# VectorE substitutes 32x32 blocks in four parts, the inverse keeps one level on TensorE, and rotary, q-k products and scores stand later

**Profiler page.** One profiled execution on the slowest core, in us unless ns is written; L12 is line 12 of the kernel. 1 busy time (PEld: TensorE's weight loads), 2 busy tenths in 40 slices (PEclk: granted clock), 3 DMA queues, 4 the chain that ended last, 5 costly groups with the idle time before them and its releaser, 6 DMA issues.

```text
span 2243.7 us, 29247 instructions
## 1 busy us (share of the span) xinstructions
PE 2217.5 (99%) x11476; PEld 1859.5 (83%) x11476; DVE 1006.5 (45%) x1422; ACT 839.7 (37%) x1483; POOL 73.9 (3%) x104
## 2 busy tenths in 40 slices
PE   7999999999999999999999999999999999999998
PEld 7888888788888888888888888887888888888887
DVE  3434324594536443442253433246934355344323
ACT  5323214655533532331252322155554325223211
POOL 0000000010000100000000000010000001000000
PEclk9999999999999999999999999999999999999999
DMA  4232222332123332222232232223311242332232
GB/s 163 94 97 95 98 95 84 130 85 67 57 76 121 107 111 98 98 94 97 82 113 94 93 103 94 99 87 116 92 58 66 79 147 87 102 102 94 94 99 80
DMA packets 71127, 215.84 MB, mean 96 GB/s; under 512 B 18928, under 2 KB 19440, under 8 KB 70256
## 3 DMA queue, kind: packets, MB, share of 16 engines
q1 hardware_dynamic: 69008, 201.82, 27.4%
q0 software_dynamic: 2016, 12.58, 1.5%
HBM read 206.77 MB, written 7.60 MB: 96 GB/s over the span
## 4 chain that ended last, share of the span: by engine, by line
PE 71%; DVE 3%; ACT 1%; DMA 1%; issue 1%; POOL 0%; SPq 0%; DVEq 0%; ACTq 0%
PE ps L510 15%; PE ps L512 15%; PE ps L511 15%; PE ps L558 6%; PE ps L557 6%; PE ps L559 6%; DMA raw<-in_wstream_dram 1%; DVE wlo L1277 1%; PE ps L774 1%; PE ps L719 1%; PE ps L522 0%; DVE tmp L1461 0%; PE ps L795 0%; PE ps L785 0%; ACT whi L897 0%
## 5 line engine op out<-in xcount | busy, mean ns | idle before, releaser
L1277 DVE TENSOR_TENSOR wlo<-raw,whi 128x1024 fp32r<-128x1024 f32 (+1 forms) x376 | 455.9, 1213 | 891.4 <-ACT whi L897 881.6
L510 PE MATMUL ps<-uhi,whi 128*128 128x512 f32 (+1 forms) x2208 | 828.1, 375 | 7.0 <-DVE attnT L1511 3.4
L512 PE MATMUL ps<-uhi,wlo 128*128 128x512 f32 (+1 forms) x2208 | 819.9, 371 | 0.0
L511 PE MATMUL ps<-ulo,whi 128*128 128x512 f32 (+1 forms) x2208 | 819.8, 371 | 0.0
L897 ACT ACTIVATE whi<-raw 128x1024 fp32r<-128x1024 f32 (+1 forms) x372 | 390.4, 1049 | 936.8 <-PE ps L512 547.9
L510 PEld LDWEIGHTS ps<-uhi,whi 128*128 128x128 f32 x2208 | 417.3, 189 | 82.7 <-issue 10.0
L512 PEld LDWEIGHTS ps<-uhi,wlo 128*128 128x128 f32 x2208 | 417.0, 189 | 71.5
L511 PEld LDWEIGHTS ps<-ulo,whi 128*128 128x128 f32 x2208 | 417.4, 189 | 70.0
L557 PE MATMUL ps<-whi,hhi 128*128 128x512 f32 x704 | 274.4, 390 | 0.0
L559 PE MATMUL ps<-whi,hlo 128*128 128x512 f32 x704 | 273.9, 389 | 0.0
L558 PE MATMUL ps<-wlo,hhi 128*128 128x512 f32 x704 | 273.9, 389 | 0.0
(11 more groups left out here) (215 smaller groups left out, 1587.3 us busy)
## 6 DMA issues: line engine op xcount, KB each, us to landing
raw<-in_wstream_dram SPq DMA_DIRECT2D x368, 512.0 KB, 3.4
x_home<-x POOLq DMA_DIRECT2D x4, 1024.0 KB, 4.2
x<-x_home POOLq DMA_DIRECT2D x2, 2048.0 KB, 8.4
gain<-in_gp_dram POOLq DMA_DIRECT2D x6, 512.0 KB, 6.4
x<-in_x_dram SPq DMA_DIRECT2D x4, 512.0 KB, 8.5
raw<-in_wstream_dram SPq DMA_DIRECT2D x8, 256.0 KB, 3.6
out_dram<-x SPq DMA_DIRECT2D x8, 256.0 KB, 2.0
rcs<-in_rope_dram POOLq DMA_DIRECT2D x2, 512.0 KB, 3.9
```

What stands on the lines that cost most here:

```text
L510: pe.matmul(o, lh, bhi, start=first, stop=False)
L511: pe.matmul(o, lh, blo, start=False, stop=False)
L512: return pe.matmul(o, ll, bhi, start=False, stop=last)
L1277: dve.tensor_tensor(wlo[:, s, 0:cols], raw[:, s % RAWS, 0:cols], whi[:, s, 0:cols].bitcast(f32), ALU.subtract) \
```

**Timings so far.**

- time before, median of 3: 2244.12 us (2244.02 to 2245.47)
- the profiled execution: time, span: 2245.52 us, 2243.7 us
- PE (TensorE) busy: 2217.5 us, 99%
- DVE (VectorE) busy: 1006.5 us, 45%
- ACT (ScalarE) busy: 839.7 us, 37%
- POOL (GpSimd) busy: 73.9 us, 3%
- granted clock of PE: 0.999

**Computes.**

```
def gated_delta_rule(q, k, v, g, beta):
    ...
    decay = jnp.exp(jnp.where(causal, gc[..., :, None] - gc[..., None, :], -jnp.inf))
    ...
    lower = jnp.where(strict, jnp.einsum('bnhid,bnhjd->bnhij', k_beta, kc) * decay, 0.0)
    a_mat = jnp.eye(CHUNK, dtype=jnp.float32) + lower
    rhs = jnp.concatenate([v_beta, k_beta * jnp.exp(gc)[..., None]], axis=-1)
    sol = lax.linalg.triangular_solve(a_mat, rhs, left_side=True, lower=True, unit_diagonal=True)
    ...
    attn_qk = jnp.einsum('bnhid,bnhjd->bnhij', qc, kc) * decay

def swa_sink_branch(q, k, v, sinks, cos, sin):
    ...
    qh = apply_rope(q.reshape(b, s, SWA_Q_HEADS, SWA_HEAD_DIM), cos, sin)
    kh = apply_rope(k.reshape(b, s, SWA_KV_HEADS, SWA_HEAD_DIM), cos, sin)
    ...
    scores = jnp.einsum('bnqkgd,bnjkd->bnkgqj', qb, kb) * SWA_HEAD_DIM ** -0.5
```

**Change tried.** The substitution works on the 32x32 diagonal blocks: each partition holds 16 of the 32 columns (SC) of one of the 64 blocks, of 32 rows (SB), and 31 rounds of two operations take the place of 15. The rounds are dealt out over the steps of chunks 14 to 17. Level 4 of the products is gone, with its Cs and Pm. The blocks leave for DRAM and return two chunks later, and `zb`, the rotary steps, the q-k products (which take banks 6 and 4 in the place of 2 and 3), the q transposes and the attention scores stand later. The products of `off`, `vx` and `zx` are written so that the two column halves of the array take part, in turn or with half of the columns each; the copies out of PSUM follow.

```diff
@@ -70,11 +70,11 @@
 K_I64, K_TRI64, K_M01 = K_S64, K_S64 + 64, K_S64 + 128
 K_I8 = K_S64 + 192
 K_LEV = K_I8 + 8
-LEVELS = (4, 5)
+LEVELS = (5,)
 TOP = LEVELS[-1]
 K_UP, K_BLK = K_LEV + 64 * len(LEVELS), K_LEV + 64 * len(LEVELS) + 64
 NCONST = K_BLK + 64
-SB = 16
+SB, SC = 32, 16
 
 
 def mix_steps():
...
@@ -91,27 +91,26 @@
     s[11] = [("evac", 8), ("evac", 9), ("evac", 10), ("evac", 11), ("silu", 7), ("kk", 2), ("kk", 3), ("conv", 8)]
     s[12] = [("conv", 9), ("silu", 8)]
     s[13] = [("conv", 10), ("silu", 9)]
-    s[14] = [("conv", 11), ("silu", 10), ("solve",)]
-    s[15] = [("evac", 12), ("evac", 13), ("evac", 14), ("evac", 15), ("silu", 11), ("swap", 0), ("swap", 1)]
-    s[16] = [("vtr", 0), ("swap", 2), ("rope", 0), ("rope", 1)]
-    s[17] = [("vtr", 1), ("swap", 3), ("zb",), ("rope", 2), ("rope", 3), ("vtr", 2)]
-    s[18] = [("qk", 0), ("qk", 1), ("vtr", 3)]
-    s[19] = [("evac", 16), ("evac", 17), ("swap", 4), ("invp", 0, 4), ("invp", 1, 4), ("rope", 4)]
-    s[20] = [("kmask",), ("vwin", 0), ("invd", 0, 4), ("qtr", 0), ("invd", 1, 4)]
-    s[21] = [("invp", 0, 5), ("vwin", 1), ("invp", 1, 5), ("qtr", 1), ("qk", 2), ("amask",)]
-    s[22] = [("invd", 0, 5), ("invd", 1, 5), ("sc", 0)]
+    s[14] = [("conv", 11), ("silu", 10), ("solve", 0)]
+    s[15] = [("evac", 12), ("evac", 13), ("evac", 14), ("evac", 15), ("silu", 11), ("swap", 0), ("swap", 1), ("solve", 1)]
+    s[16] = [("vtr", 0), ("swap", 2), ("solve", 2)]
+    s[17] = [("vtr", 1), ("swap", 3), ("solve", 3), ("vtr", 2)]
+    s[18] = [("rope", 0), ("rope", 1), ("vtr", 3)]
+    s[19] = [("evac", 16), ("evac", 17), ("swap", 4), ("zb",), ("qk", 0), ("qk", 1)]
+    s[20] = [("vwin", 0), ("rope", 2), ("rope", 3)]
+    s[21] = [("invp", 0, 5), ("vwin", 1), ("invp", 1, 5), ("rope", 4), ("kmask",), ("qtr", 0), ("qk", 2)]
+    s[22] = [("invd", 0, 5), ("invd", 1, 5)]
     s[23] = [("evac", i) for i in range(18, 22)] + [("zcp",), ("vx", 0), ("vx", 1)]
-    s[22].insert(0, ("qtr", 2))
-    s[23].insert(4, ("qtr", 3))
-    s[24] = [("zx", 0), ("zx", 1), ("lq",)]
-    s[25] = [("qk", 3), ("wt", 0), ("wt", 1)]
+    s[22].insert(0, ("qtr", 1))
+    s[23].insert(4, ("qtr", 2))
+    s[24] = [("qtr", 3), ("zx", 0), ("zx", 1), ("amask",)]
+    s[25] = [("qk", 3), ("lq",), ("wt", 0), ("wt", 1)]
     s[26] = [("wt", 2), ("wt", 3)]
     for n in range(NCH):
-        if n:
-            s[22 + n].append(("sc", n))
-        s[23 + n].insert(0, ("scn", n))
-        s[24 + n].append(("pt", n))
-        s[25 + n].append(("pv", n))
+        s[23 + n].append(("sc", n))
+        s[24 + n].insert(0, ("scn", n))
+        s[25 + n].append(("pt", n))
+        s[26 + n].append(("pv", n))
     for t in range(TT):
         s[25 + 3 * t].append(("sv", t))
         s[26 + 3 * t].append(("so", t))
...
@@ -152,7 +151,7 @@
     if k == "kk":
         return ((7, 4, 6, 5)[x],)
     if k == "qk":
-        return ((2, 3, 7, 5)[x],)
+        return ((6, 4, 7, 5)[x],)
     if k == "invp":
         return (4,) if x == 0 else (6,)
     if k == "zx":
...
@@ -270,9 +269,9 @@
         vn = at("vn", [P, H, P], 50 * kb)
         Cs = at("Cs", [P, 16, CH], 52 * kb)
         Pm = at("Pm", [P, 16, CH], 56 * kb)
-        tri = at("tri", [P, SB, SB], 57 * kb)
-        sol = at("sol", [P, SB * (SB + 1)], 58 * kb)
-        prod = at("prod", [P, 64], 59.25 * kb)
+        tri = at("tri", [P, SB, SB], 148 * kb)
+        sol = at("sol", [P, SB * SC + SC], 52 * kb)
+        prod = at("prod", [P, SC * SC], 58 * kb)
         blk = at("blk", [P, 16, SB], 56 * kb)
         Zf = at("Zf", [P, 16, P], 52 * kb)
         NN = at("NN", [P, 16, P], 60 * kb)
...
@@ -303,8 +302,8 @@
             return ps[p0:p1, b * SEQ + lo:b * SEQ + lo + n]
 
         x_home = nc.dram_tensor("x_home", [P, TT, D], f32).ap()
-        dg_home = nc.dram_tensor("dg_home", [P, SB * (P + 1)], f32).ap()
-        sol_home = nc.dram_tensor("sol_home", [16, 8, SB, SB], f32).ap()
+        dg_home = nc.dram_tensor("dg_home", [CH, SB * (P + 1)], f32).ap()
+        sol_home = nc.dram_tensor("sol_home", [2, 16, 4, SB, SC], f32).ap()
 
         def sem(name, per, grant=0):
             return Signal(ctx.enter_context(nc.semaphore(name)), per, grant)
...
@@ -415,6 +414,18 @@
 
             return tmp[:, (2, 3, 4, 5, 2)[i], :]
 
+        def column_tile(b, c):
+
+            return bank(b, (c % 8) // 2 * CH, CH, CH * (c % 2), CH * (c % 2) + CH)
+
+        def column_tiles(b, a):
+
+            return bank(b, 0, 4 * CH, CH * a, CH * a + CH).rearrange("p (n c) -> p n c", c=CH)
+
+        def every_other(v, i, a):
+
+            return v[:, 8 * i:8 * i + 8, :].rearrange("p (n o) c -> p n o c", o=2)[:, :, a, :]
+
         def many(v, n):
 
             return v.rearrange("p (a c) -> p a c", a=1).to_broadcast([P, n, 64])
...
@@ -478,19 +489,22 @@
                         for t in range(TT):
                             b = banks_of(("kk", t))[0]
                             sp.wait_ge(misc_out[b].h, misc_out[b].at(L, USE[("kk", t), b] + 1))
-                        rows = dg_home.rearrange("(c n) r -> c (n r)", n=8)[:, 0:P * P].rearrange("c (p k) -> p c k", k=P)
+                        rows = dg_home.rearrange("(c n) r -> c (n r)", n=4)[:, 0:P * P].rearrange("c (p k) -> p c k", k=P)
                         for a in range(2):
                             h = slice(CH * a, CH * a + CH)
                             sp.dma_start(rows[h, :, h], NN[h, :, 0:CH]).then_inc(dg_out.h, 16)
                     elif j == 13:
                         sp.wait_ge(dg_out.h, dg_out.at(L, 32))
-                        sp.dma_start(tri[:, :, :], dg_home[:, 0:SB * P].rearrange("q (i k) -> q i k", k=P)[:, :, 0:SB]).then_inc(tri_in.h, 16)
-                    elif j == 16:
+                        for a in range(2):
+                            sp.dma_start(tri[CH * a:CH * a + CH, :, :], dg_home[:, 0:SB * P].rearrange("q (i k) -> q i k", k=P)[:, :, 0:SB]) \
+                              .then_inc(tri_in.h, 16)
+                    elif j == 18:
                         sp.wait_ge(sol_done.h, sol_done.at(L, 1))
-                        sp.dma_start(sol_home.rearrange("c n i j -> (c n) (i j)"), sol[:, 0:SB * SB]).then_inc(sol_out.h, 16)
-                    elif j == 17:
+                        sp.dma_start(sol_home.rearrange("a c n i j -> (a c n) (i j)"), sol[:, 0:SB * SC]).then_inc(sol_out.h, 16)
+                    elif j == 19:
                         sp.wait_ge(sol_out.h, sol_out.at(L, 16))
-                        sp.dma_start(blk[:, :, :], sol_home.rearrange("c n i j -> (n i) c j")).then_inc(blk_in.h, 16)
+                        for a in range(2):
+                            sp.dma_start(blk[:, :, SC * a:SC * a + SC], sol_home[a].rearrange("c n i j -> (n i) c j")).then_inc(blk_in.h, 16)
                 ffn(L, 1)
             for t in range(TT):
                 for half in range(2):
...
@@ -671,11 +685,13 @@
                                              Cs[q, 8 * i:8 * i + 8, :], start=True, stop=True)
                         done(last, 6 + i)
                     elif k == "off":
-                        i = step[1]
+                        i, n = step[1], SEQ // 2
                         use(L, step, 4 + i)
                         pe.wait_ge(gs01_done.h, gs01_done.at(L, 1))
-                        done(pe.matmul(bank(4 + i, 0, SEQ, 0, CH), con[:, K_STRICT:K_STRICT + CH], Cs01[:, 8 * i:8 * i + 8, :],
-                                       start=True, stop=True), 4 + i)
+                        for a in range(2):
+                            last = pe.matmul(bank(4 + i, n * a, n, CH * a, CH * a + CH), con[:, K_STRICT:K_STRICT + CH],
+                                             Cs01[:, 8 * i + 4 * a:8 * i + 4 * a + 4, :], start=True, stop=True)
+                        done(last, 4 + i)
                     elif k == "qtr":
                         t = step[1]
                         use(L, step, 5)
...
@@ -743,7 +759,7 @@
                             got(("invd", i, TOP), b)
                         free_of_waits()
                         for c in range(8 * i, 8 * i + 8):
-                            last = pe.matmul(bank(6 + i, (c % 8) * CH, CH, CH, P), NN[0:CH, c, CH:P], Zt[0:CH, c, :], start=True, stop=True)
+                            last = pe.matmul(column_tile(6 + i, c), NN[0:CH, c, CH:P], Zt[0:CH, c, :], start=True, stop=True)
                         done(last, 6 + i)
                     elif k == "zx":
                         i, b = step[1], banks_of(step)[0]
@@ -751,7 +767,7 @@
                         got(("vx", i), 6 + i)
                         free_of_waits()
                         for c in range(8 * i, 8 * i + 8):
-                            last = pe.matmul(bank(b, (c % 8) * CH, CH, 0, CH), NN[CH:P, c, CH:P], Z[CH:P, c, :], start=True, stop=True)
+                            last = pe.matmul(column_tile(b, c), NN[CH:P, c, CH:P], Z[CH:P, c, :], start=True, stop=True)
                         done(last, b)
                     elif k == "wt":
```

(52 more changed lines are left out.)

**Estimate beforehand.** The prediction took TensorE, busy 99% of the span, as the bound. Per layer, 6 us lost to waits less 10.5 us gained, over two layers, gave 2 x (6 - 10.5) = -9 us: 2235 us, range 2226 to 2247 us.

**Effect.** The kernel now needs 0.64% more time.

| | before | after |
|---|---|---|
| time, median | 2244.07 us | 2260.15 us (2257.93 to 2261.55) |
| ratio | | 1.0064, 95% interval 1.0052 to 1.0076 |
| span of the profiled execution | 2243.7 us | 2256.1 us |
| PE busy | 2217.5 us | 2207.0 us |
| PE not busy | 26.2 us | 49.1 us |

The account below looks back on a forecast made before the run.

Parts of the forecast that it names:

- The price of the substitution: On VectorE: 62 operations with 9,550 elements, 11.8 + 9.6 = 21.4 us a layer against 7.1.
- alternate column halves: On TensorE: products with NN and their second product save about 4 us, the split decay product 2 us.
- Dropping level 4 of the inverse: On TensorE, over both layers: removed products worth 4.5 + 4.55 + 5.9 us, about 15 us.
- 8 us of waits a layer: On TensorE: 8 us of waits a layer against 2.3 before the change, so 6 us lost.
- chunk 19: VectorE's split of this weight chunk comes about 1 us late for TensorE.
- chunk 20: VectorE's split of this weight chunk comes 2 to 3 us late for TensorE.
- the returning blocks: The solved blocks return just after chunk 21, costing 2 to 3 us.
- PSUM bank 5: The later rotary step keeps this bank from the second query transpose, 0 to 4 us.
- The prediction's way to a slower kernel: Late blocks and key rotary bring waits to 15 us a layer, about 2249 us; chance of slower 0.16.

**Why the prediction was wrong.**

The prediction was 2235 us, faster; the kernel took 2260.15 us, slower by 0.64%. In what follows a chunk is one piece of the weight stream, numbered within the mixer; its split on VectorE makes the low part that TensorE's products need, and a big product is one of 512 columns.

**The cause.** The longer substitution on VectorE makes TensorE wait, and in the mixer these waits, with the lower clock behind them, are worth more than the matmuls it saves. TensorE waited 13.7 and 14.0 us in the two mixers, where it waited 2.2 and 2.3 us before, and 22 and 18 more big products ran at half clock, which is 4.3 and 3.5 us; saved were 9.3 us a mixer. These make 6.5 and 5.9 us of the 8.2 and 6.6 us by which the mixers grew. The longest wait, 9.1 and 9.9 us, came about through two in-order queues behind VectorE, and with ScalarE's queue alone in another order 13.6 of the 16.1 us were gone. With half of the rounds left out and the two queues behind them put in order, the kernel took 2228.67 us, 17.6 us below the kernel before; its traces leave about 1 us a mixer for the rest of the change (the later rotary, q-k products and scores).

**What held.** The price of the substitution was forecast at 21.4 us a layer from 0.19 us for each operation and 1 ns for each element; its four parts took 5.1 + 7.0 + 6.1 + 3.6 = 21.8 us. An operation on 16 elements took 0.17 us and one on 256 took 0.42 us. The Trainium skill, in "VectorE: DVE Perf Modes", section "The TRN2 errata", says that VectorE pays a fixed cost for each instruction whatever its size; by that rule the trace agrees. That the work would be faster in alternate column halves held as well: 64 ns a product became 36 ns, and the products with two column halves alone, put into the kernel before, brought 3.8 us. The Trainium skill, in "TensorE: Matmul & The Clock Gate", Part 3, says that small matmuls at different tile positions run at the same time; the trace agrees, with 4.1 us of busy time that became 2.3 us.

**A smaller miss: the saving.** Dropping level 4 of the inverse was forecast at 15 us of TensorE time and all together at 21 us; the groups show 13.3 us and 18.6 us. The forecast priced the products of Pm with Z that go at their share, 5.9 of 8.8 us, but the 64 of 192 that stay take 4.4 us, so that 4.4 us were saved. The column halves were taken for 6 us and gave 5.3 us of busy time.

**The step that failed: the waits.** The prediction laid out 8 us of waits a layer: 1 us for chunk 19, 2 to 3 us for chunk 20, 2 to 3 us for the returning blocks and 0 to 4 us for PSUM bank 5, which the rotary keeps. They were 14 us, and two things were wrong in it.

First, it asked only when VectorE's splits would be done. Taken together that was forecast well: 3 to 4 us for chunks 19 and 20, and TensorE waited 3.5 us (3.1 us in layer 1), all of it at chunk 19, after which it was free at 507.4 us and chunk 20's split was done at 507.1 us. But TensorE stood until 516.57 us, 9.1 us (9.9 us in layer 1), for a bank. ScalarE copies sk, a result of the projection, out of it only after it has rounded chunk 22; the load of chunk 22 needs the buffer that the split of chunk 20 frees; and in SyncE's queue this load stood behind a store that waited for the last round. The delay of one split on VectorE so became a load of 3.9 us (511.01 to the rounding at 514.88), a rounding of 1.06 us and a copy, all in a row. With the copy put ahead of the rounding alone the kernel took 2248.32 us, 2.5 us above before; with the store and the fetch behind it put one chunk later alone 2250.56 us, 4.8 us above. Both pieces are therefore shown. The same ScalarE queue held TensorE before the change, too, for 0.27 us in layer 0:

```profile
506.84 0.47 PE L510 MATMUL ps<-uhi,whi 128*128 128x512 f32 x1 [0.27 <-ACT sk L1041]
```

The row is small, but it named the edge that became the longest wait. The Trainium skill, in "TensorE: Matmul & The Clock Gate", section "Architectural detail: the array is 16× 32×32, not 1× 128×128", calls ScalarE and VectorE strict FIFOs; the trace agrees, as the copy started within 0.1 us of the rounding's end though TensorE had written its data some 10 us earlier.

Second, the terms were not where the forecast put them. The wait for chunk 19 was 3.5 us and not 1: the q-k products that had stood in front of it were moved behind it, and they take 2.0 us at the full clock, so TensorE came for it sooner (read from the order of the steps; no run put them back). For bank 5 and for the returned blocks no wait was recorded in this kernel; with the copy of sk put first, 2.4 us a layer came up at the inverse's first product.

**A term that was missing: the clock.** The prediction priced waits at their own length. After the wait of 3.47 us the granted clock in the next 10 us was 0.71, and the big products started every 0.43 us in the place of 0.23. Over both mixers the big products alone lost 7.8 us by this.

**Only order, or also amount?** With all 31 rounds of the substitution, but its second to fourth part each behind the next split and both queues in order, no split was late, and still the kernel took 2251.98 us: TensorE waited 8.4 and 8.8 us in front of the inverse's first product. So the amount counts by itself. The chain from the first round to the first product of the inverse is longer than what TensorE has to do meanwhile. The forecast's waits for the blocks (2 to 3 us) were this edge, undersized. The last 1.3 us of it, in layer 0, are time for which Cs was there and VectorE still read the banks of the moved q-k products.

**The other side as forecast.** The prediction's way to a slower kernel was 15 us of waits a layer, giving 2249 us. The waits came close to that, 14 us, and the time was 11 us higher: 7.8 us by the clock in the big products, 2.4 us by the smaller saving and 2.4 us left over in the two mixers, less 2.3 us for waits that were about 1 us a layer shorter, 10.3 us together. That the waits agree is in part luck: the blocks and the rotary of the keys, which this way named, were not what TensorE waited for.

**What stays open.** Why the clock fell once more in some mixers (at 544 us in layer 0 of the kernel after) with no wait recorded in front of it. What the 2.4 us left over in the two mixers are made of. And what the full change would take with both queues in order but the rounds in their places: that kernel was not run.

**What to carry to other kernels.**

When work is added to an engine that feeds the bottleneck, don't stop at the data that the bottleneck wants next: list every semaphore that its next instruction waits for, and for each one what stands ahead of it in the queue of the engine that gives it, including the queue that issues loads. A wait on slow work in a shared issue queue is paid by everything behind it; putting one store, and the fetch that follows it, one load later brought 11 us here. And price the latency of the whole chain (rounds, round trip, masks, bank release) against the work that covers it, since putting the splits in a better order only moved the wait to the chain's end.

**What the runs showed of the hardware beyond what was expected.**

- The clock fell after short waits, and not after all of them. In the kernel with only the column halves, 8 big products of layer 1 ran at 0.43 us after a wait of 1.86 us; in the kernel before none did after 1.72 us. After 3.47 us and 9.13 us (the kernel after) it was low each time, for the 12 big products up to the q-k products and for 6.
- It also fell without a recorded wait: at 544 us of the kernel after, 6 big products ran at 0.43 us, behind 3.9 us of 64x64 products with 32 columns that followed one another closely.
